# End of a mixture-of-experts layer: the last expert tile finished slot by slot and scattered to the outputs, token gathers without weights, their rows added by VectorE and GpSimd

## The chip, the core and the metric

The kernel runs on one core of a Trainium2 chip. TensorE (PE) multiplies matrices, VectorE (DVE), ScalarE (ACT) and GpSimd (POOL) do the rest, SyncE (SP) issues most loads and stores. An SBUF tile has 128 partitions. The metric is the device time of one execution in microseconds; the number to forecast is the median over runs of the changed kernel.

## The reference, cut to what matters

One transformer layer and a final norm are computed for 512 sample tokens and 128 prompt tokens, width 1024. All that the change touches is the second half of the layer, a mixture of 16 experts of which each token uses two:

```python
top_v, top_i = lax.top_k(masked, TOP_K)              # two experts of a token
wts = top_v / jnp.sum(top_v, axis=-1, keepdims=True)
hid = silu(h @ w_gate[e]) * (h @ w_up[e])            # for each expert e
moe = sum over the two experts of wts * (hid @ w_down[e])
x = x + gate2 * moe                                  # gate2 differs for prompt and sample
y = rms(x, final_norm_g)                             # y_prompt (128 rows), y_sample (512 rows)
```

## The kernel before

The 640 tokens are five tiles of 128 rows: tiles 0 to 3 sample, tile 4 prompt (`NT = 5`). Up to some 940 us the kernel does the token mixing and the router; from there to 1256 us the experts.

The experts run over 13 slot tiles of 128 rows (`NTILES = 13`). The groups "SQSQSQS" stand for a single expert in one tile (S) and four experts in three tiles, 96 slots of one and 32 of another (Q). GpSimd scatters each token's normalised row to the slots of its two experts in DRAM (`scratch_x`, L2829), loads the rows of each slot tile back (L2854 to L2858), PE transposes them and multiplies by the gate, up and down weights that SP streams through a ring, DVE multiplies the down result by the gate of the residual (`slot_out`, L2456 and L2462), and ACT stores the slot rows to `scratch_out`. `MOE_STEPS` is the written order of the steps rows, gate, up, turn and down of the 13 tiles; each engine walks through it, and semaphores (`up_full`, `down_half0`, ...) tie the engines together.

Slot tiles 0 to 11 go back through DRAM: when tile 11 is stored, GpSimd issues ten indirect gathers (L2900), two rows for each token, and DVE adds them with their routing weights, `combine(t)` (L2504). Slot tile 12 stays on the chip: its rows are multiplied by weighted selector matrices, made by DVE (`last_tile_rows`) and turned by PE (`turn_last`, L1162), in 20 matmuls (L1180), and DVE adds the sums to the residual, `add_last(t)` (L2509). Then ACT squares the five tiles (L1713), DVE works out five inverse roots in one sequence of small instructions (L2599, L1735 to L1740), scales the five tiles (L2603), and SP stores them (L1367).

`general_passes` (L465) is a branch on each engine for tokens that found no slot; with these inputs it isn't taken. Before, it stands ahead of the final norm. Line L2906 is the end of the program: a `DRAIN` on every engine and a barrier.

Of the kernel before, what the change touches and what calls it, by code (L numbers as in the profile page):

```python
# [12 lines left out]
P = 128  # L13
# [19 lines left out]
CAP, CAP_SMALL = 128, 96  # L33
PASSES = -(-(T - CAP_SMALL) // CAP)
# [12 lines left out]
def build(nc, a, STOP=99):  # L47
# [199 lines left out]
    NROWS = r.take(NT, D)  # L247
# [44 lines left out]
    WP, WPG = r.take(2, NT), r.take(2, NT)  # L292
# [5 lines left out]
    LAST_AT = r.take(NT, 2)  # L298
# [4 lines left out]
    ROWS2 = r.take(2, D)  # L303
    ROWS_END = r.at
# [21 lines left out]
    TURNED = Region(AQK_AT + 4096 + D).take(NT, P)  # L326
    LAST = Region(ROWS_END).take(4, P)
    LAST = [LAST[:, t, :] for t in range(4)] + [Region(AQK_AT + 4096 + D + NT * P).take(P)]
    assert ROWS_END + 4 * P == 4 * T and AQK_AT + 4096 + D + (NT + 1) * P <= 21248
    SQ_DUMP = [THB.rearrange("p b c -> p (b c)"), ROWS2[:, 1, :]]  # L330
    FG = COLS[:, 2].rearrange("p k c -> p (k c)")
    GATED = COLS[:, 3].rearrange("p k c -> p (k c)")
    FROM, PAST_96 = KM[:, 7, 1:1 + NTILES], KM[:, 7, 14:15]
# [63 lines left out]
    t_combined, t_sq = (sem(n) for n in ("tile_combined", "final_squares"))  # L397
    last_known, last_turned, last_kept = sem("last_tile_rows_known"), sem("last_tile_rows_turned"), sem("last_tile_rows_kept")
    last_gated, last_full, sq_again = sem("last_tile_gated"), sem("last_tile_spread"), sem("final_squares_again")
    fin_in, fin_ready = sem("final_gain_in"), sem("final_rows_ready")  # L400
# [61 lines left out]
    def general_passes(eng, one_pass, afterwards=None):  # L462

        most = most_of[eng] if eng in most_of else most_known(eng)
        with eng.If(most > 0):  # L465
            eng.sem_inc(joined, 1)
# [83 lines left out]
    scratch_x = nc.dram_tensor("scratch_x", (SPARE + 2 * NT * P, D), F32).ap()  # L550
# [42 lines left out]
    LAST_TURN, SPREAD_BANK = 6, (0, 2, 5, 0, 2)  # L593
# [31 lines left out]
    def _(pe):  # L625
# [530 lines left out]
        def turn_last():  # L1156

            pe.wait_ge(last_known, 1)
            pe.wait_ge(col_d, LAST_TURN + 1)
            pe.wait_ge(col_a, LAST_TURN + 1)  # L1160
            for t in range(NT):
                last = nc.tensor.transpose(banks[:, t // 3, P * (t % 3):P * (t % 3) + P], LAST[t], ident[:])  # L1162
            last.then_inc(last_turned, 1)

        for kind, t in MOE_STEPS:
            if (kind, t) == ("rows", LAST_TURN + 1):
                pe.wait_ge(last_kept, 1)
            steps[kind](t)
            if (kind, t) == ("rows", LAST_TURN):
                turn_last()  # L1170

        for t in range(NT):
            if t == 2:
                pe.wait_ge(out_d, NTILES)
                pe.wait_ge(out_a, NTILES)
            if t >= 3:
                pe.wait_ge(t_combined, t - 2)
            for half in range(2):
                pe.wait_ge(last_gated, half + 1)
                last = mm(banks[:, SPREAD_BANK[t] + half, :], TURNED[:, t, :], GATED[:, 512 * half:512 * half + 512], start=True, stop=True)  # L1180
            last.then_inc(last_full, 1)

# [53 lines left out]
    def _(sp):  # L1236
# [126 lines left out]
        general_passes(sp, sp_pass)  # L1363
        for t in range(NT):
            sp.wait_ge(fin_ready, t + 1)
            dst = a["y_sample"][0, P * t:P * (t + 1), :] if t < NS else a["y_prompt"][0]
            sp.dma_start(dst, X2[:, t, :]).then_inc(out_done, 16)  # L1367
        sp.wait_ge(out_done, 16 * NT)
# [3 lines left out]
    def _(act):  # L1372
# [300 lines left out]
        for kind, t in MOE_STEPS:  # L1673
            steps[kind](t)

# [33 lines left out]
        def squares_of_all(signal):  # L1709
            for t in range(NT):  # L1710
                if signal is t_sq:
                    act.wait_ge(t_combined, t + 1)
                A(SQ_DUMP[t % 2], X2[:, t, :], ACT.Square, accum_out=small[:, t:t + 1]).then_inc(signal, 1)  # L1713
                if t >= 1:
                    act.wait_ge(signal, t)
            act.wait_ge(signal, NT)

        def squares_again():
            act.wait_ge(combined, NT * PASSES)
            squares_of_all(sq_again)  # L1720

        squares_of_all(t_sq)
# [4 lines left out]
    def _(dve):  # L1727
# [496 lines left out]
        def normed(t):  # L2224
            s, h = 0 if t < NS else 1, NROWS[:, t, :]
# [64 lines left out]
        def choose_second(part):  # L2290
# [9 lines left out]
            dve.sem_inc(routing, 1)  # L2300

        c_spare = ROUTE[:, 18:20, :].rearrange("p a b -> p (a b)").rearrange("p (t k) -> p t k", t=NT)

        def places(part):
# [19 lines left out]
            done(stt(CIDX[:, lo:hi, :], pf, SPARE_ROW, spare, ALU.add, ALU.add))  # L2324
            dve.sem_inc(routing, 1)
# [9 lines left out]
        def expert_order(counts):  # L2335
# [10 lines left out]
            dve.sem_inc(routing, 1)  # L2346

        def slots_of_choices():
# [13 lines left out]
            for k, m_ in enumerate((M1, M2)):  # L2362
# [61 lines left out]
        def slot_columns(t):  # L2424
            dve.wait_ge(row_t, t + 1)
# [11 lines left out]
        def slot_up(t):  # L2437
            u = unit_of["up", t]
            dve.wait_ge(gu_free, u)
            dve.wait_ge(gu_full, u + 1)  # L2440
            tt(HID[:, t % 3, :], HID[:, t % 3, :], banks[:, (2, 3, 7)[u % 3], :], ALU.mult).then_inc(gu_free, 1)
# [4 lines left out]
        def slot_out(t):  # L2446
# [3 lines left out]
            for half, (full, emptied) in enumerate(((dn0, out_d), (dn1, out_a))):  # L2450
                ns = slice(512 * half, 512 * half + 512)
                if t == NTILES - 1:
                    combine(1 + half)
                dve.wait_ge(full, n + 1)
                if t == NTILES - 1:
                    tt(GATED[:, ns], banks[:, 5 + half, :], GAIN[:, ns], ALU.mult).then_inc(last_gated, 1)  # L2456
                    dve.wait_ge(last_gated, half + 1)
                    dve.sem_inc(emptied, 1)
                    continue
# [5 lines left out]
        def prompt_rows():  # L2465
# [6 lines left out]
            fours = lambda x: x.rearrange("p (g j) -> p g j", j=4)  # L2472
            done(cp(fours(BOUND[:, 0:12])[:, :, 0], SAMPLES[:, 0:3]))
            done(cp(BOUND[:, 12:13], SAMPLES[:, 3:4]))
            quads, owner = fours(BOUND[:, 0:12])[:, :, 1:4], fours(SAMPLES[:, 4:16])
            done(cp(quads, owner[:, :, 0:3]))
            done(tt(BEYOND, owner[:, :, 3:4].broadcast_to([P, 3, 3]), quads, ALU.subtract))
            done(stt(quads, BEYOND, PAST_96, quads, ALU.mult, ALU.add))
# [3 lines left out]
        def last_tile_rows():  # L2482

            for t in (0, 1, 2, 4, 3):
                other = TURNED[:, 3, :] if t == 3 else LAST[3]
                going(ts(LAST[t], PLACES, LAST_AT[:, t, 0:1], WP[:, 0, t:t + 1], ALU.is_equal, ALU.mult))
                done(ts(other, PLACES, LAST_AT[:, t, 1:2], WP[:, 1, t:t + 1], ALU.is_equal, ALU.mult))
                done(tt(LAST[t], LAST[t], other, ALU.add))
            dve.sem_inc(last_known, 1)

        def keep_last():

            dve.wait_ge(last_turned, 1)
            for bank, ts_ in enumerate((slice(0, 3), slice(3, NT))):
                n = ts_.stop - ts_.start
                going(cp(TURNED[:, ts_, :], banks[:, bank, 0:P * n].rearrange("p (a b) -> p a b", a=n)))
            dve.wait_ge(dve_step, steps_so_far())
            dve.sem_inc(last_kept, 1)

        def combine(t):  # L2500
            dve.wait_ge(t_y_in[t], 32)
            for k in range(2):
                y = YR_P[:, k, :] if t == NT - 1 else YR[:, t, k, :]
                done(stt(X2[:, t, :], y, WP[:, k, t:t + 1], X2[:, t, :], ALU.mult, ALU.add))  # L2504

        def add_last(t):
            dve.wait_ge(last_full, t + 1)
            b = SPREAD_BANK[t]
            done(tt(X2[:, t, :], X2[:, t, :], banks[:, b:b + 2, :].rearrange("p b c -> p (b c)"), ALU.add))  # L2509
            dve.sem_inc(t_combined, 1)  # L2510

        steps = dict(rows=slot_columns, gate=slot_gate, up=slot_up, turn=lambda t: None, down=slot_out)
        for kind, t in MOE_STEPS:
# [3 lines left out]
            if (kind, t) == ("up", 0):  # L2517
                prompt_rows()
            if (kind, t) == ("up", 2):
                last_tile_rows()  # L2520
            if (kind, t) == ("rows", LAST_TURN + 1):
                most_of[dve] = most_known(dve)
            if (kind, t) == ("gate", NTILES - 1):
                slot_gain(t)
                combine(0)
            if (kind, t) == ("rows", LAST_TURN):
                keep_last()
        add_last(0)
        combine(3)
        add_last(1)  # L2530
        combine(4)
# [436 lines left out]
```

## Time and profile before

| what | us |
|---|---|
| median of 3 runs (1289.39 to 1293.4) | 1292.4 |
| the profiled execution | 1289.23 |
| its span | 1287.5 |
| PE busy | 1197.3 (93%) |
| DVE busy | 547.4 (43%) |
| POOL busy | 221.2 (17%) |
| ACT busy | 217.6 (17%) |

PE is the busy engine over the whole span, and the page's slices show the DMA engines full in the expert stage. Neither tells what limits the last 40 us: there PE runs dry, and times are read from the timeline of each engine. A number in brackets behind a row is the idle time of the engine before it and what ended it.

### The profile page before, as it was taken

What the parts mean: (1) busy time and instruction counts of PE and PEld (TensorE: products, weight loads), DVE (VectorE), ACT (ScalarE), POOL (GpSimd) and SP (SyncE); (2) the same over time, 40 slices, a digit from 0 to 9 for tenths busy, and PEclk for the clock granted to TensorE, in tenths of its full rate; (3) what the DMA queues carried; (4) which work ended last, traced back from release to release, by engine and by line L of the source; (5) the groups of instructions that cost most, each with busy time, mean ns of one, the idle gap of its engine ahead of it and who ended that gap; (6) DMA issues with size and microseconds to landing.
All of it is one profiled execution on the core that took longest, in us unless ns stands there. A gap on an engine that the chain in (4) does not pass through costs nothing. (4 is left out here: it accounts for less than half of the span.)

```text
span 1287.5 us, 15066 instructions
## 1 busy us (share of the span) xinstructions
PE 1197.3 (93%) x5900; PEld 585.5 (45%) x5900; DVE 547.4 (43%) x1255; ACT 217.6 (17%) x533; POOL 221.2 (17%) x329
## 2 busy tenths in 40 slices
PE   3989999999988999999999999999879998999993
PEld 2446564464856544444444444445543343343331
DVE  5585728749445313323312322434781321121246
ACT  3121021103352222222210000101101000001001
POOL 3029100010089330000000123320120000000030
PEclk9899998999999999999999999999799998999997
DMA  9432410140310181101203467662189999999982
GB/s 322 165 127 22 88 66 21 66 66 1 131 52 21 66 306 53 66 3 63 66 0 132 163 215 273 206 251 84 46 306 362 401 372 370 388 372 388 399 305 85
DMA packets 94158, 221.73 MB, mean 172 GB/s; under 512 B 7464, under 2 KB 9272, under 8 KB 93568
## 3 DMA queue, kind: packets, MB, share of 16 engines
q1 hardware_dynamic: 78000, 173.37, 37.5%
q0 software_dynamic: 14128, 41.01, 10.6%
q10 hardware_dynamic: 1952, 6.31, 1.2%
q8 instruction: 49, 0.80, 0.3%
q14 instruction: 29, 0.24, 0.1%
HBM read 190.19 MB, written 28.38 MB: 170 GB/s over the span
## 5 line engine op out<-in xcount | busy, mean ns | idle before, releaser
L886 PE MATMUL banks<-wring,HT 128*128 128x512 f32 x480 | 216.6, 599 | 0.0
L1126 PE MATMUL banks<-REG 128*32 128x512 f32 x1008 | 177.3, 596 | 0.0
L673 PE MATMUL banks<-wring,HT 128*128 128x512 f32 (+1 forms) x400 | 159.7, 559 | 0.5 <-ACT REG L1442 0.5
L1019 PE MATMUL banks<-wring,REG 128*128 128x512 f32 x320 | 139.4, 594 | 1.5 <-DVEq L433 1.5
L886 PEld LDWEIGHTS banks<-wring,HT 128*128 128x128 f32 x480 | 88.1, 191 | 95.7 <-issue 93.3
L673 PEld LDWEIGHTS banks<-wring,HT 128*128 128x128 f32 x400 | 76.3, 193 | 78.4 <-issue 75.3
L1019 PEld LDWEIGHTS banks<-wring,REG 128*128 128x128 f32 x320 | 60.1, 190 | 78.2 <-issue 76.1
L1126 PE MATMUL banks<-wring,REG 128*32 128x512 f32 x432 | 80.8, 624 | 3.6 <-DMA REG<-w_gate 3.6
L1126 PEld LDWEIGHTS banks<-REG 128*32 128x32 f32 x1008 | 47.3, 110 | 67.1 <-issue 67.1
L1041 PE MATMUL banks<-wring,REG 128*128 128x512 f32 x160 | 69.7, 593 | 0.0
L2138 DVE TENSOR_REDUCE REG<-banks 128x1 f32<-128x640 f32 (+1 forms) x40 | 26.8, 712 | 72.5 <-PE banks L960 72.5
L649 PE MATMUL banks<-ident,REG 128*128 128x128 f32 x250 | 38.3, 308 | 20.5 <-ACT REG L1412 7.7
L1126 PE MATMUL banks<-HT,REG 128*32 128x512 f32 x288 | 56.5, 593 | 0.0
L2144 DVE COPY REG<-banks 128x640 f32<-128x640 f32 (+1 forms) x40 | 26.9, 713 | 54.3 <-PE banks L970 54.3
L649 PEld LDWEIGHTS banks<-ident,REG 128*128 128x128 f32 x250 | 32.2, 159 | 32.7 <-ACT REG L1412 7.9
L2435 DVE SCALAR_TENSOR_TENSOR REG<-HT,banks 128x512 f32<-128x512 f32 x13 | 8.9, 688 | 88.5 <-ACT HT L1655 88.3
L1041 PEld LDWEIGHTS banks<-wring,REG 128*128 128x128 f32 x160 | 30.0, 190 | 35.4 <-issue 35.4
L1512 ACT ACTIVATE REG<-banks 128x512 f32<-128x512 f32 x30 | 17.8, 595 | 158.8 <-PE banks L886 158.8
L1122 PE MATMUL banks<-REG 128*128 128x512 f32 x96 | 42.6, 597 | 1.4 <-ACT REG L1662 1.4
L2462 DVE TENSOR_TENSOR REG<-banks,REG 128x512 f32<-128x512 f32 x24 | 16.6, 692 | 58.0 <-PE banks L1126 32.7
L752 PE MATMUL banks<-wring,HT 128*128 128x512 f32 x80 | 39.6, 653 | 1.4 <-DVE HT L1906 1.4
L1126 PEld LDWEIGHTS banks<-wring,REG 128*32 128x32 f32 x432 | 21.2, 115 | 38.1 <-issue 38.1
(406 smaller groups left out, 1516.6 us busy)
## 6 DMA issues: line engine op xcount, KB each, us to landing
wring<-w_in SPq DMA_DIRECT2D x11, 2048.0 KB, 7.7
REG<-w_down SPq DMA_DIRECT2D x10, 2048.0 KB, 18.1
REG<-w_gate SPq DMA_DIRECT2D x9, 2048.0 KB, 24.1
HT<-w_ada SPq DMA_DIRECT2D x8, 2048.0 KB, 8.6
REG<-w_up SPq DMA_DIRECT2D x8, 2048.0 KB, 20.6
wring<-w_up SPq DMA_DIRECT2D x7, 2048.0 KB, 16.7
scratch_x<-REG POOLq DMA_DIRECT2D x17, 512.0 KB, 10.4
wring<-w_gate SPq DMA_DIRECT2D x4, 2048.0 KB, 17.7
```

The lines of the kernel that those rows point to most:

```text
L649: last = nc.tensor.transpose(out[:, P * j:P * j + P], src, ident[:])
L673: last = mm(out[:, 0:cols], HT[:, k, P * t:P * t + P], w[:, k, 0:cols], start=k == 0, stop=k == KD - 1)
L752: last = mm(outs[t], HT[:, k, P * t:P * t + P], w[:, k, :], start=k == 0, stop=k == KD - 1)
L886: last = mm(chan.bank(), HT[:, k, P * (i % NT):P * (i % NT) + P], gate[1][:, k, :], start=k == 0, stop=k == KD - 1)
L1019: last = mm(out, x[:, k, P * t:P * t + P], w[:, k, :], start=k == 0, stop=k == 3)
L1041: last = mm(out, MERT[:, k, P * t:P * t + P], out_w[n][1][:, k, :], start=k == 0, stop=k == KD - 1)
L1122: last = mm(out, columns(k), ws[0][:, k, cols], start=k == 0, stop=k == ks - 1)
L1126: last = mm(out[js, :], columns(k)[:, js], ws[j == 3][:, k, cols], start=k == 0, stop=k == ks - 1)
L1512: chan.give(A(TG[GATE_ORDER[i // NT]][:, i % NT, :], src, ACT.Tanh, scale=0.5))
L2138: V_.tensor_reduce(AMAX[:, half:half + 1], flat[:, 1024 * half:1024 * half + P * n], AX.X, ALU.max, negate=True).then_inc(s_max[half], 1)
L2144: cp(PT[half][:, 0:n, P * b:P * b + P], flat[:, 1024 * half:1024 * half + P * n].rearrange("p (c q) -> p c q", c=n)).then_inc(pt_ready[hal ...
L2462: done(tt(OUT[:, n % 2, ns], banks[:, 5 + half, :], GAIN[:, ns], ALU.mult))
```

## The change

Each row in `scratch_x` gets eight more words (`W = D + 8`): the token's number, its two places and its two probabilities. So a slot knows its token and its weight. DVE works out the weight for each slot tile (`slot_weights(t)`, six small instructions) and multiplies it into the hidden rows (`slot_up`). Rows that come back are already weighted.

ACT stores the residual of each token tile to DRAM right after its second norm's square (`scratch_residual`, five stores of 512 KB), and the two places of each token (`scratch_places`).

Slot tile 12 isn't spread over the tokens any more. GpSimd gathers, by the token number of each slot, the residual (L2998) and, with an indirect gather that adds to what is there, the token's row from its other expert (L3004). DVE adds the slot's own result (L2525): the 128 slots of tile 12 then hold 128 finished token rows, which get a root of their own and are scattered to the outputs (`y_prompt` L3017, `y_sample` L3023) over what the plain stores wrote for these tokens. So the scatter to `y_sample` waits until the four plain stores have landed (`out_done`). `y_prompt` is written by two scatters with no overlap, and by no plain store.

The ten token gathers stay (L3007), their rows are added without weights: tiles 0 to 3 by DVE (`add_gathered`, L2571, two adds of 128x1024 each), tile 4 by GpSimd (L3011). The final scaling is divided: GpSimd multiplies tiles 2 and 3 by the norm's gain (L3015) and ACT by the root, DVE does the others. The roots of tiles 0 to 3 and of the slot tile are one sequence (L2576 to L2582), that of tile 4 a second. The branch for tokens without a slot moves to the end of the program on all engines.

```diff
@@ PE: all that follows the steps goes
-            if (kind, t) == ("rows", LAST_TURN):
-                turn_last()
-        for t in range(NT):
-            for half in range(2):
-                pe.wait_ge(last_gated, half + 1)
-                last = mm(banks[:, SPREAD_BANK[t] + half, :], TURNED[:, t, :], GATED[...], start=True, stop=True)
@@ SP
-        general_passes(sp, sp_pass)
-        for t in range(NT):
-            sp.wait_ge(fin_ready, t + 1)
-            sp.dma_start(dst, X2[:, t, :]).then_inc(out_done, 16)
+        for t in range(NS):
+            if t in BY_SCALAR:
+                sp.wait_ge(xn_ready, NT + BY_SCALAR.index(t) + 1)
+            else:
+                sp.wait_ge(fin_ready, 1 + BY_VECTOR.index(t) + 1)
+            sp.dma_start(y_rows(t), FIN[t]).then_inc(out_done, 16)
+        general_passes(sp, sp_pass, rows_again_out)
+        sp.wait_ge(out_done, 16 * NS)
+        sp.wait_ge(last_out, 16 * 3)
@@ ACT
+            act.dma_start(scratch_x2[P * t:P * t + P, :], X2[:, t, :]).then_inc(x2_out, 16)
+        for t in range(3):
+            final_square(t)
+        last_square(0)
+        final_square(3)
+        last_square(1)
+        final_square(4)
+        final_scale(2)
+        final_scale(3)
@@ DVE
-            tt(HID[:, t % 3, :], HID[:, t % 3, :], banks[...], ALU.mult).then_inc(gu_free, 1)
+            stt(HID[:, t % 3, :], HID[:, t % 3, :], SLOT_W[:, t:t + 1], banks[...], ALU.mult, ALU.mult).then_inc(gu_free, 1)
-                    tt(GATED[:, ns], banks[:, 5 + half, :], GAIN[:, ns], ALU.mult).then_inc(last_gated, 1)
+                    if half == 0:
+                        dve.wait_ge(last_in, 32)
+                    done(tt(GATED[:, ns], banks[:, 5 + half, :], GAIN[:, ns], ALU.mult))
+                    tt(LAST_ROWS[:, ns], LAST_ROWS[:, ns], GATED[:, ns], ALU.add).then_inc(last_summed, 1)
+                    if half == 0:
+                        add_gathered(3)
+        dve.wait_ge(t_sq, 4)
+        dve.wait_ge(sq_ready, len(ROOT_PARTS) + NT + 2)
+        final_roots(0, LAST_SUM + 1)
+        scaled(LAST_FIN, LAST_ROWS, LAST_SUM)
+        for t in BY_VECTOR:
+            scaled(FIN[t], X2[:, t, :], t)
+        dve.wait_ge(t_sq, NT)
+        final_roots(SUM_AT[NT - 1], SUM_AT[NT - 1] + 1)
+        scaled(FIN[NT - 1], X2[:, NT - 1, :], SUM_AT[NT - 1])
@@ POOL, behind the row loads
+        pool.indirect_dma_start(LAST_PLACES, None, scratch_places, by_row(LAST_ID)).then_inc(pay_in, 16)
+        pool.wait_ge(dn1, NTILES - 2)
+        pool.indirect_dma_start(LAST_ROWS, None, scratch_x2, by_row(LAST_ID)).then_inc(last_in, 16)
+        pool.wait_ge(dn1, NTILES - 1)
...
+        pool.indirect_dma_start(LAST_ROWS, None, scratch_out, by_row(LAST_OTHER), compute_op=ALU.add).then_inc(last_in, 16)
...
+                pool.indirect_dma_start(GATHERED[t][k], None, scratch_out, by_row(CIDG[:, t, k:k + 1])).then_inc(t_y_in[t], 16)
+        pool.wait_ge(t_y_in[NT - 1], 32)
+        for k in range(2):
+            nc.gpsimd.tensor_tensor(X2[:, NT - 1, :], X2[:, NT - 1, :], GATHERED[NT - 1][k], ALU.add).then_inc(pool_step, 1)
+        for t in BY_SCALAR:
+            pool.wait_ge(t_combined, t + 1)
+            nc.gpsimd.tensor_tensor(FIN[t], X2[:, t, :], FG, ALU.mult).then_inc(pool_step, 1)
+        pool.wait_ge(fin_ready, 1)
+        pool.indirect_dma_start(a["y_prompt"][0], by_row(LAST_PROMPT), LAST_FIN, None, ...).then_inc(last_out, 16)
+        pool.wait_ge(fin_ready, 4)
+        pool.indirect_dma_start(a["y_prompt"][0], by_row(PROMPT_KEPT), FIN[NT - 1], None, ...).then_inc(last_out, 16)
+        pool.wait_ge(out_done, 16 * NS)
+        pool.indirect_dma_start(a["y_sample"][0], by_row(LAST_SAMPLE), LAST_FIN, None, ...).then_inc(last_out, 16)
```

The end of GpSimd's program before: the load of the last slot tile's rows, the ten gathers, and the branch.

```order
L2854 DMA REG<-scratch_x 128x1024
L2900 DMA REG<-scratch_out,sel 128x1024 x8
L2900 DMA HT<-scratch_out,sel 128x1024 x2
L460 TENSOR_LOAD sel
L460 ISA x2
L465 COMPARE_AND_BRANCH
```

The same place now (L3011 adds tile 4, L3015 is the gain of tiles 2 and 3).

```order
L2996 DMA small<-scratch_places,small 128x2
L2998 DMA REG<-scratch_residual,small 128x1024
L3004 DMA REG<-scratch_out,small 128x1024
L3007 DMA REG<-scratch_out,sel 128x1024 x8
L3007 DMA HT<-scratch_out,sel 128x1024 x2
L3011 TENSOR_TENSOR REG<-REG,HT 128x1024 x2
L3015 TENSOR_TENSOR REG<-REG 128x1024 x2
L3017 DMA y_prompt<-REG,small 128x1024
L3020 DMA y_prompt<-HT,small 128x1024
L3023 DMA y_sample<-REG,small 512x1024
L478 COMPARE_AND_BRANCH
```

GpSimd's last work was a gather that landed before the final norm; now it is a scatter that follows the plain stores, with four elementwise instructions and three gathers more ahead of it.

The end of DVE's program before (L2504 adds weighted gathered rows, L2456 is half of tile 12's result, L2509 adds the spread sums).

```order
L2444 SCALAR_TENSOR_TENSOR REG<-REG,sel 128x1024
L2504 SCALAR_TENSOR_TENSOR REG<-REG,sel 128x1024 x2
L2441 TENSOR_TENSOR REG<-REG,banks 128x512
L2504 SCALAR_TENSOR_TENSOR REG<-REG,sel 128x1024 x2
L2456 TENSOR_TENSOR REG<-banks,REG 128x512
L2504 SCALAR_TENSOR_TENSOR REG<-REG,sel 128x1024 x2
L2456 TENSOR_TENSOR REG<-banks,REG 128x512
L2509 TENSOR_TENSOR REG<-REG,banks 128x1024
L2504 SCALAR_TENSOR_TENSOR REG<-REG,sel 128x1024 x2
L2509 TENSOR_TENSOR REG<-REG,banks 128x1024
L2504 SCALAR_TENSOR_TENSOR REG<-HT,sel,REG 128x1024 x2
L2509 TENSOR_TENSOR REG<-REG,banks 128x1024 x3
```

The same place now (L2571 adds gathered rows, L2479 is `slot_up`, L2525 adds the slot's result to its token's row).

```order
L2511 SCALAR_TENSOR_TENSOR REG<-REG,sel 128x1024
L2571 TENSOR_TENSOR REG<-REG 128x1024 x2
L2479 SCALAR_TENSOR_TENSOR REG<-REG,small,banks 128x512
L2571 TENSOR_TENSOR REG<-REG 128x1024 x4
L2523 TENSOR_TENSOR REG<-banks,REG 128x512
L2525 TENSOR_TENSOR REG<-REG 128x512
L2571 TENSOR_TENSOR REG<-REG 128x1024 x2
L2523 TENSOR_TENSOR REG<-banks,REG 128x512
L2525 TENSOR_TENSOR REG<-REG 128x512
L2616 TENSOR_TENSOR small<-small 128x1
L2576 TENSOR_SCALAR small<-small 128x5
```

The roots (L2576) now follow tile 12's second half at once; the five additions from PSUM and the additions of tile 4 are no longer DVE's.

## Rows read from the trace of the kernel before

**Rows 1.** Stages: window, its length, busy us of PE, PEld, DVE, ACT, POOL (instructions), clock, DMA share, GB/s.
```profile
880.00:930.00 50.00, 45.56 (x179) 27.78 (x179) 30.70 (x101) 6.45 (x12) 1.68 (x3) 0.90 0.06 22
1100.00:1230.00 130.00, 129.31 (x1032) 45.37 (x1028) 27.88 (x36) 9.52 (x16) 2.56 (x5) 1.00 1.03 388
1256.00:1287.00 31.00, 9.61 (x22) 3.53 (x20) 20.95 (x30) 5.69 (x10) 0.00 (x0) 0.70 0.22 87
```
**Rows 2.** Chain that ended last, in order of time: start, us, what.
```profile
1271.82 1.90 issue
...
1274.71 1.42 issue
...
1277.94 1.29 DVE REG L2603
```
**Rows 3.** Timeline of DVE at the end: start, us, line, instruction, count, idle before.
```profile
1247.27 0.69 DVE L2441 TENSOR_TENSOR REG<-REG,banks 128x512 f32<-128x512 f32 x1 [0.27 <-PE banks L1122]
...
1256.64 0.69 DVE L2456 TENSOR_TENSOR REG<-banks,REG 128x512 f32<-128x512 f32 x1
...
1266.56 3.95 DVE L2509 TENSOR_TENSOR REG<-REG,banks 128x1024 f32<-128x1024 f32 x3
1273.72 0.17 DVE L2599 TENSOR_SCALAR small<-small 128x5 f32<-128x5 f32 x1 [3.21 <-issue]
...
1277.94 6.07 DVE L2603 SCALAR_TENSOR_TENSOR REG<-REG,small 128x1024 f32<-128x1024 f32 x5
```
**Rows 4.** Timeline of ACT: the last square.
```profile
1270.66 1.06 ACT L1713 ACTIVATE HT<-REG 128x1024 f32<-128x1024 f32 x1
```
**Rows 5.** Line L1367, the output stores: ns min/median/max, first and last start, then landing.
```profile
L1367 SPq DMA_DIRECT2D y_prompt<-REG x1: 332/332/332, 1284.0 to 1284.0; - x1
...
DMA to landing us min/median/max: 2.7/2.9/3.1
```
**Rows 6.** Timeline of PE: 16 of the 20 selector matmuls.
```profile
1256.32 7.33 PE L1180 MATMUL banks<-REG 128*128 128x512 f32 x16
```
**Rows 7.** Timeline of POOL: first, second and last of ten gathers.
```profile
1237.53 1.02 POOL L2900 DMA_INDIRECT REG<-scratch_out,sel  x1 [77.30 <-DMA scratch_out<-REG]
1238.86 0.96 POOL L2900 DMA_INDIRECT REG<-scratch_out,sel  x1 [0.30 <-issue]
...
1250.39 1.01 POOL L2900 DMA_INDIRECT HT<-scratch_out,sel  x1 [0.31 <-issue]
```
**Rows 8.** Line L2900: landing of the gathers.
```profile
DMA to landing us min/median/max: 4.2/6.4/6.9
```
**Rows 9.** Line L2906, the program's end.
```profile
L2906 POOLq DRAIN  x1: 10582/10582/10582, 1257.4 to 1257.4; - x1
...
L2906 ACTq DRAIN  x1: 81/81/81, 1273.1 to 1273.1; - x1
...
L2906 SPq COMPARE_BRANCH  x1: 38/38/38, 1287.1 to 1287.1; - x1
L2906 SPq DRAIN  x1: 13/13/13, 1287.3 to 1287.3; - x1
```
**Rows 10.** Timeline of DVE in the mixing stages, beside POOL.
```profile
408.72 4.27 DVE L2105 TENSOR_TENSOR REG<-REG 128x512 f32<-128x512 f32 x2 [0.24 <-DVE REG L2107]
...
432.51 1.06 DVE L1735 TENSOR_SCALAR REG<-REG 128x20 int32<-128x20 int32 x1
433.60 0.18 DVE L1737 TENSOR_TENSOR REG<-REG 128x20 f32<-128x20 f32 x1
```
**Rows 11.** Timeline of POOL in the same stretches.
```profile
409.47 1.28 POOL L2761 TENSOR_TENSOR REG<-REG 128x512 f32<-128x512 f32 x1
...
432.44 1.09 POOL L2765 TENSOR_TENSOR REG<-REG 128x512 f32<-128x512 f32 x1
```
**Rows 12.** Line L2829, the scatter of rows to the slots: landing.
```profile
DMA to landing us min/median/max: 3.3/4.0/10.7
```
**Rows 13.** Timeline of PE: its wait for weights in the expert stage.
```profile
1065.72 1.07 PE L1126 MATMUL banks<-wring,REG 128*32 128x512 f32 x3 [3.61 <-DMA REG<-w_gate]
```

More of the change, by code:

```diff
@@ L33 @@
 CAP, CAP_SMALL = 128, 96
+W = D + 8
+NOWHERE = 4096
 PASSES = -(-(T - CAP_SMALL) // CAP)
@@ L246, in build @@
     NROWS_AT = r.at
-    NROWS = r.take(NT, D)
+    NROWS = r.take(NT, W)
     LCOLS = r.take(2, KD, P)
@@ L2471, in prompt_rows @@
             red(SAMPLES, CMPA, ALU.add)
[L2472 to L2478, printed above, removed]
+            by_slot(BOUND, SAMPLES)
@@ L2491, in keep_last, with prompt_kept @@
[L2491 to L2500, printed above, removed]
+        def prompt_kept():
+            x, y = LAST_TMP[:, 0:1], LAST_TMP[:, 1:2]
+            done(tt(x, IN_LAST[:, NT - 1, 0:1], IN_LAST[:, NT - 1, 1:2], ALU.add))
+            done(ts(y, SPARE_ROW, -float(SPARE), None, ALU.add))
+            done(stt(PROMPT_KEPT, x, float(NOWHERE), y, ALU.mult, ALU.add))
@@ new lines, in last_tokens @@
+        def last_tokens():
+            number = PAY[:, NTILES - 1, 0:1]
+            x, y, z = (LAST_TMP[:, j:j + 1] for j in range(3))
+            dve.wait_ge(dve_step, steps_so_far())
+            going(ts(LAST_ID, number, -1.0, 0.0, ALU.add, ALU.max))
+            done(ts(x, number, 0.0, float(NOWHERE), ALU.is_equal, ALU.mult))
+            dve.sem_inc(last_known, 1)
+            done(stt(y, number, -1.0, x, ALU.add, ALU.add))
+            going(cp(LAST_SAMPLE, y))
+            done(ts(z, y, float(SAMPLE), 2.0 * NOWHERE, ALU.is_lt, ALU.mult))
+            done(stt(LAST_PROMPT, y, -float(SAMPLE), z, ALU.add, ALU.add))
@@ L2512, in _, with final_roots @@
-        steps = dict(rows=slot_columns, gate=slot_gate, up=slot_up, turn=lambda t: None, down=slot_out)
+                done(tt(X2[:, t, :], X2[:, t, :], GATHERED[t][k], ALU.add))
+            dve.sem_inc(t_combined, 1)
+        def final_roots(lo, hi):
+            mean, half, y, u = (small[:, b + lo:b + hi] for b in (8, 32, 16, 24))
+            done(ts(mean, small[:, lo:hi], 1.0 / D, EPS, ALU.mult, ALU.add))
+            done(ts(y.bitcast(I32), mean.bitcast(I32), -0.5, float(0x5f3759df), ALU.mult, ALU.add))
+            done(ts(half, mean, -0.5, None, ALU.mult))
+            for _ in range(3):
+                done(tt(u, y, y, ALU.mult))
+                done(tt(u, u, half, ALU.mult))
+                done(stt(y, u, 1.5, y, ALU.add, ALU.mult))
@@ L2513, in _ @@
+        steps = dict(rows=slot_columns, gate=slot_gate, up=lambda t: slot_up(t) if t else None, turn=lambda t: None, down=slot_out)
         for kind, t in MOE_STEPS:
@@ L2833, in _ @@
         nc.gpsimd.memset(PACE[:, 0:1], 0.0).then_inc(pool_step, 1)
-        pool.wait_ge(pool_step, 2)
+        pool.wait_ge(route_in, 64)
+        nc.gpsimd.memset(NROWS[:, :, D + 5:W], 0.0).then_inc(pool_step, 1)
+        for t in range(NT):
+            nc.gpsimd.tensor_scalar(NROWS[:, t, D:D + 1], SPARE_ROW, float(P * t + 1 - SPARE), None, ALU.add).then_inc(pool_step, 1)
+        pool.wait_ge(pool_step, POOL_STEPS)
         for t in range(4):
```

265 lines of the change are left out of this document (169 added, 96 removed).

## The prediction

> **What bounds the kernel now.** I read the stages first, then the chain that ended last, then the end of each engine's timeline, then the program's last line. The stages [rows 1] show two regimes. From 1100 to 1230 us PE is busy 129.3 of 130 us and the DMA engines are full (1.03, 388 GB/s): the expert stage is bound by PE and the weight stream, and small work on DVE or POOL is covered there. From 1256 us PE works 9.6 of 31 us at a DMA share of 0.22: a chain of dependent steps. It is this chain that the change rebuilds.
>
> Before, it runs so. Slot tile 12's second half is ready at 1257.33 (1256.64 + 0.69) [rows 3], 16 selector matmuls follow from 1256.32 on [rows 6], DVE's last additions end at 1270.51 (1266.56 + 3.95), the last square at 1271.7 [rows 4]. Then the branch: 1.90 us from 1271.82 to the first root instruction, and 1.42 us more in the middle of the sequence [rows 2], marked as issue. The roots end at 1277.9, five scalings take 6.07 us [rows 3], the last store is issued at 1284.03 and lands 3.1 us later [rows 5], and the span ends at 1287.5. The profiled execution takes 1289.23 us, 1.73 us over its span and 3.2 us under the median of 1292.4; I work out a difference on the span and add it to the median.
>
> **What goes.** The selector matmuls and their additions, DVE's 13.2 us from tile 12's second half to the last addition, and the branch's 1.90 + 1.42 us leave the path. That is some 16.5 us of the 30 behind 1257.3, and new steps take their place.
>
> **What is added early.** The extra DVE instructions for each slot tile are about seven of 0.17 us (as the small root instruction [rows 3]), 1.5 us for each tile, on an engine busy 27.9 of 130 us; they hide beside PE. The five residual stores fall where the DMA share is 0.06 [rows 1]: nothing. Rows of 1032 words move 0.8% more, and a small load is issued ahead of slot tile 2's rows (about 0.55 us on POOL). What comes later there is taken up in PE's 3.6 us wait for weights at 1062 [rows 13], unless the weights themselves come later: three small copies stand ahead of the order of the experts, 0.5 us. I take E = +0.7 us, with bounds of 0 and +2.5 (a scatter's slower landing, 4.0 against 3.3 us [rows 12], and all the small steps unhidden).
>
> **The gathers.** POOL issues the accumulating gather first, then the ten. They follow each other every 1.3 us (1237.53, 1238.86, ..., 1250.39) and land 4.2 to 6.9 us after issue [rows 7, 8]; in a full stretch their spacing in landing is nearer 1.4. The last lands some 1256.1 us (1250.39 + 5.7), no later than the drain's start at 1257.4 [rows 9]. No row shows an accumulating gather. Bounds: one gather's time (+1.3) and, if it reads its target as well and is paid three times, +4. I take +2.3, near the plain gather's row: tile 4's rows land at 1258.4. Tile 0's rows come 1.3 us later too, and DVE adds them ahead of the last `slot_up`; that instruction waited only 0.27 us for PE at 1247.27 [rows 3], so it comes about +1.0 us later (0 to +2.2), and PE's last down halves with it. Tile 12's second half is then ready at 1258.3.
>
> **DVE beside GpSimd.** This is the term that decides. At 432.51 a DVE instruction of 128x20 took 1.06 us while a POOL instruction of 1.09 us ran from 432.44 [rows 10, 11]; its like afterwards took 0.18. And two DVE additions of 128x512 with both inputs in SBUF took 4.27 us beside POOL's [rows 10, 11], where one of 128x1024 takes 1.29 alone [rows 2]. So each waits for the whole of the other's instruction, in turn.
>
> The changed kernel puts four POOL instructions of 128x1024 into just this stretch. One of 128x512 took 1.28 us [rows 11]; I estimate 2.35 for the double (bounds 2.0 and 2.55). From 1258.4: first add to 1260.8, DVE's last half addition in the gap (0.7), second add to 1263.8, tile 2's gain to 1266.3, tile 3's to 1268.8, one or two root instructions squeezed in at each seam. Some five of thirteen root instructions get in; the other eight or nine take 0.2 us each: roots at 1270.7, against 1277.9 before. Without the lock they would be done at 1262.6 (tile 12's squares, each half some 0.7) + 13 x 0.2 = 1265.2.
>
> The Trainium skill bears on this: "SBUF — State Buffer", section "SBUF: two separate sides", says that VectorE and GpSimd share a pair of ports as an exclusive lock, held for the whole instruction, if VectorE runs a two-port mode or has two SBUF inputs. The trace agrees (1.06 against 0.18 us), and without that rule the roots would come at 1265.2 instead of 1270.7.
>
> **Scalings, stores, scatters.** Three DVE scalings of 1.29 [rows 2] end at 1274.6; ACT has by then scaled tiles 2 and 3 (1.06 each [rows 4], from 1270.7). Second roots 12 x 0.2, tile 4's scaling 1.3: 1278.3. SP issues tile 1's store at 1274.6, those of tiles 2 and 3 behind it; 2.9 us to landing [rows 5] and 1.3 us for each further 512 KB at 390 GB/s [rows 1] give 1280.1. POOL, free from the prompt scatter (1278.3 + 1.0), waits for that and issues the last scatter from 1280.1 to 1281.1. It lands 3.3 us later at the least [rows 12].
>
> **The drain.** POOL's `DRAIN` at the end of the program took 10.58 us, from 1257.4, when all that it had issued had landed; ACT's took 0.08, SP's 0.01 [rows 9]. Before, it lay hidden beside the final norm. In the changed kernel POOL's last instruction is the last scatter, so the drain begins at 1281.3 and ends at 1291.9. I know no reason in the trace for its length. Bounds: 3.3 us (the scatter's own landing, no more) and 11 (grown with the DMAs issued). I take the row, 10.6.
>
> The Trainium skill says otherwise: "VectorE: DVE Perf Modes", section "The DRAIN you can't avoid", gives some 12 ns for the drains at the end on every engine. SP's 13 ns agree, POOL's 10582 ns don't; by the page the span would be that of the first rival below.
>
> **The sum.** 1281.3 + 10.6 + 0.2 (SP's last steps [rows 9]) + E 0.7 = 1292.8, against 1287.5: +5.3 us. On the median: **1297.7 us**. The new end wins 7.2 us up to the roots and loses it to two later stages, the scatter behind the plain stores and the drain behind the scatter.
>
> **Rivals.**
> 1. *The drain costs nothing there.* If its 10.58 us came from what DVE did beside it (DVE was busy nearly throughout), or from gathers long retired, the end is the last scatter: 1280.1 + 3.5 + 0.4 + 0.7 = 1284.7, that is -2.8 us, 1289.6. For it: every other engine's drain is under 0.1 us, but for DVE's wait for its own work. Against: nothing on POOL was open at 1257.4.
> 2. *Drain and no lock.* Roots at 1265.2, scalings to 1269.1, prompt scatter to 1274, last scatter to 1275, drain to 1285.8, +0.9: 1286.7, that is -0.8 us, 1291.6. Against: the rows of the lock.
> 3. *Neither.* Last scatter issued at 1274, lands 1277.5, +1.1: 1278.6, -8.9 us, 1283.5. This is the faster side: it decides if POOL's drain falls to the scatter's own landing and the additions don't meet.
> 4. *The forecast and a slow accumulating gather.* +4 instead of +2.3, E = 2.5 and the late `slot_up` at 2.2: some +9 us, 1301.
>
> That the change doesn't do what it says I hold for unlikely: the order of both engines is plain.
>
> **How the numbers follow.** Forecast 0.45, rivals 0.25, 0.08, 0.13 and 0.09 in their order. The likeliest case by itself: 1294 to 1301 (drain 8 to 11, the four POOL instructions 8 to 10.2). Measured noise is 0.3%, 3.9 us: faster is below 1288.5, slower above 1296.3. A quarter of the forecast's chance lies under 1296.3, so slower is 0.34 + 0.09 = 0.43; faster is rival 3 and the lower part of rival 1, 0.13 + 0.07 = 0.20; the rest, 0.37, is no change. The range from 1286 to 1301 leaves out most of rival 3 and the upper half of rival 4, under 0.2.
>
> **What would show it.** In the changed profile: POOL's drain as the last long row and its length; POOL's four additions and products of 128x1024 near 2.35 us, back to back; DVE root instructions of 1 to 2 us between them, then of 0.17; first root's end at 1270.7; no issue gap of 1.4 to 1.9 us in the roots; the accumulating gather's landing; PE's end at 1257 to 1258. A drain under 4 us, or roots by 1266, makes the forecast wrong on the fast side; PE waits that are longer by over 2 us before 1240 us on the slow one.

## The result, and the profile after

The changed kernel takes 1301.9 us, the median of four runs (1301.4 to 1303.6), against 1291.7 of the kernel before, now of four runs too; the ratio is 1.0081, its 95% interval 1.0064 to 1.0098. It is slower by 10.2 us (0.8%); 5.3 were forecast, and the time lies 0.9 us above the range.

The two profiled spans differ by more, 1300.7 against 1287.5 us, and part of that is chance: an ACT instruction at 907.41 us in the one stands at 910.75 in the other, and 3.2 of these 3.3 us are there at 614 us, ahead of the first changed instruction. So I measure the end from a mark that both have, the last slot tile's gate activation on ACT:

```profile
1240.30 0.60 ACT L1655 ACTIVATE HT<-banks 128x512 f32<-128x512 f32 x1 [13.20 <-PE banks L1122]
```

```profile
1244.79 0.60 ACT L1661 ACTIVATE HT<-banks 128x512 f32<-128x512 f32 x1 [13.20 <-PE banks L1140]
```

From the mark to the end of the span there are 47.2 us before and 55.9 after: the end alone costs 8.7 us more. The expert stage adds 1.15 (4.49 at the mark less 3.34 at 907 us).

GpSimd's timeline after (start, us, line, instruction, idle before), which answers to [rows 7]:

```profile
1233.73 1.92 POOL L2998 DMA_INDIRECT REG<-scratch_residual,small  x1 [0.31 <-issue]
1243.73 1.63 POOL L3004 DMA_INDIRECT REG<-scratch_out,small  x1 [8.08 <-DMA scratch_out<-REG]
1245.66 1.00 POOL L3007 DMA_INDIRECT REG<-scratch_out,sel  x1 [0.31 <-issue]
...
1258.54 0.95 POOL L3007 DMA_INDIRECT HT<-scratch_out,sel  x1 [0.30 <-issue]
1266.30 6.18 POOL L3011 TENSOR_TENSOR REG<-REG,HT 128x1024 f32<-128x1024 f32 x2 [6.81 <-DMA HT<-scratch_out,sel]
1272.56 4.65 POOL L3015 TENSOR_TENSOR REG<-REG 128x1024 f32<-128x1024 f32 x2
1281.34 1.24 POOL L3017 DMA_INDIRECT y_prompt<-REG,small  x1 [4.13 <-DVE REG L2612]
1287.21 0.99 POOL L3020 DMA_INDIRECT y_prompt<-HT,small  x1 [4.63 <-DVE HT L2612]
1290.30 0.97 POOL L3023 DMA_INDIRECT y_sample<-REG,small  x1 [2.10 <-issue]
```

Three things are to be seen. The last gather keeps GpSimd waiting until 1266.3, 21.5 us behind the mark; it landed 21.4 us behind it, and 15.8 before. The four elementwise instructions take 10.8 us, one behind the other. And the last scatter is issued 1.3 us after the stores that it waits for have landed (GpSimd leaves that wait at 1289.0, row of its line below).

The same stretch on DVE, answering to [rows 3]:

```profile
1252.81 2.49 DVE L2571 TENSOR_TENSOR REG<-REG 128x1024 f32<-128x1024 f32 x2 [5.51 <-DMA REG<-scratch_out,sel]
1255.52 0.75 DVE L2479 SCALAR_TENSOR_TENSOR REG<-REG,small,banks 128x512 f32<-128x512 f32 x1 [0.23 <-DVE REG L2571]
...
1263.60 0.69 DVE L2523 TENSOR_TENSOR REG<-banks,REG 128x512 f32<-128x512 f32 x1 [2.29 <-PE banks L1140]
...
1268.51 1.77 DVE L2525 TENSOR_TENSOR REG<-REG 128x512 f32<-128x512 f32 x1
1271.23 1.26 DVE L2616 TENSOR_TENSOR small<-small 128x1 f32<-128x1 f32 x1 [0.95 <-ACT REG L1739]
1272.53 0.17 DVE L2576 TENSOR_SCALAR small<-small 128x5 f32<-128x5 f32 x1
1272.74 2.20 DVE L2577 TENSOR_SCALAR small<-small 128x5 int32<-128x5 int32 x1
1274.97 2.26 DVE L2578 TENSOR_SCALAR small<-small 128x5 f32<-128x5 f32 x1
1277.27 0.17 DVE L2580 TENSOR_TENSOR small<-small 128x5 f32<-128x5 f32 x1
...
1279.19 3.68 DVE L2612 SCALAR_TENSOR_TENSOR REG<-REG,small 128x1024 f32<-128x1024 f32 x3 [0.16 <-DVE small L2582]
```

Root instructions of 2.2 us stand between others of 0.17, and end where a GpSimd instruction ends: 1277.23 is 1272.56 + 4.65, to 0.02 us. The two issue gaps of [rows 2] are gone. And `slot_up` stands behind the additions of tile 0's rows; PE waits 4.7 us for it, 0.9 before. The turn and the down product of slot tile 12 on PE, before and after:

```profile
1248.01 0.66 PE L1143 MATMUL banks<-ident,REG 128*128 128x128 f32 x4 [0.88 <-DVE REG L2441]
1249.35 7.13 PE L1122 MATMUL banks<-REG 128*128 128x512 f32 x16 [0.69 <-ACT REG L1662]
```

```profile
1256.32 1.11 PE L1161 MATMUL banks<-ident,REG 128*128 128x128 f32 x4 [4.71 <-DVE REG L2479]
1258.12 8.87 PE L1140 MATMUL banks<-REG 128*128 128x512 f32 x16 [0.69 <-ACT REG L1668]
```

The 16 matmuls take 8.9 us instead of 7.1. What differs is the granted clock (third number from the end of these rows, before and after): 1.00 before and 0.50 now, that is 1.2 instead of 2.4 GHz, behind the 4.7 us in which PE waited.

```profile
1248.00:1253.00 5.00, 4.30 (x13) 2.15 (x14) 2.55 (x2) 0.60 (x1) 2.98 (x2) 1.00 1.01 400
```

```profile
1256.00:1261.00 5.00, 3.99 (x8) 2.04 (x9) 4.79 (x5) 2.67 (x5) 2.88 (x3) 0.50 1.02 393
```

So DVE takes the first half of slot tile 12 (L2523) 18.8 us behind the mark. Before it was 12.9:

```profile
1253.16 0.69 DVE L2456 TENSOR_TENSOR REG<-banks,REG 128x512 f32<-128x512 f32 x1 [2.57 <-PE banks L1122]
```

The program's last lines, answering to [rows 9]:

```profile
L3023 POOLq MOVE  x1: 29/29/29, 1289.0 to 1289.0; - x1
L3023 POOL DMA_INDIRECT y_sample<-REG,small x1: 966/966/966, 1290.3 to 1290.3; - x1
```

```profile
L3041 POOLq DRAIN  x1: 9838/9838/9838, 1290.6 to 1290.6; - x1
L3041 SPq COMPARE_BRANCH  x1: 38/38/38, 1294.0 to 1294.0; - x1
L3041 SPq DRAIN  x1: 13/13/13, 1294.1 to 1294.1; - x1
```

SP has seen every output land at 1294.0; the drain holds the program for 6.3 us more.

### The profile page after: what moved, and what is told of

Same layout as the page of the kernel before. It is cut to its first block, busy times and chain, and to the rows that moved or that the text cites. A ratio compares the mean times of both kernels' runs of the same rounds, so it can differ in the third digit from the quotient of the medians.

```text
span 1300.7 us, 15153 instructions
## 1 busy us (share of the span) xinstructions
PE 1191.9 (92%) x5875; PEld 584.1 (45%) x5875; DVE 557.3 (43%) x1352; ACT 221.3 (17%) x539; POOL 243.7 (19%) x346
## 4 chain that ended last, share of the span: by engine, by line
PE 75%; DMA 8%; DVE 8%; POOL 4%; ACT 2%; issue 2%; SPq 0%; DVEq 0%; POOLq 0%; ACTq 0%
PE banks L904 15%; PE banks L1144 15%; PE banks L1037 10%; PE banks L691 8%; PE banks L1059 5%; PE banks L1140 3%; PE banks L770 3%; PE banks L978 2%; DMA REG<-w_gate 2%; PE banks L667 2%; PE banks L677 2%; DMA REG<-REG 2%; PE banks L1000 1%; PE banks L988 1%; PE banks L861 1%
## 5 line engine op out<-in xcount | busy, mean ns | idle before, releaser
L1059 PEld LDWEIGHTS banks<-wring,REG 128*128 128x128 f32 x160 | 29.9, 190 | 35.4 <-issue 35.4
L1517 ACT ACTIVATE REG<-banks 128x512 f32<-128x512 f32 x30 | 17.8, 596 | 159.6 <-PE banks L904 159.6
L2954 POOL DMA_DIRECT2D REG<-scratch_x x9 | 4.7, 521 | 190.5 <-issue 180.6
## 6 DMA issues: line engine op xcount, KB each, us to landing
scratch_x<-REG POOLq DMA_DIRECT2D x17, 516.0 KB, 10.5
```

What stands on the lines that cost most here:

```text
L1059: last = mm(out, MERT[:, k, P * t:P * t + P], out_w[n][1][:, k, :], start=k == 0, stop=k == KD - 1)
```

## The experiments

A version's gain is the difference of two medians, of 4 to 12 runs but for two versions that ran once. The intervals of the three edits that gain 2.3 to 3.3 us overlap with that of the changed kernel (1.0064 to 1.0098): by the times alone these gains aren't clear of the noise, and what carries them is the profile behind the mark.

**The drain.** First, the changed kernel without GpSimd's drain.

```diff
-    block = ctx.enter_context(nc.Block())
+    block = ctx.enter_context(nc.Block(no_gpsimd_drain=True))
```

> The changed kernel without GpSimd's drain at the end of the program (the end barrier stays). Theory (the drain is a fixed cost of some 10 us that now stands last): the span ends when the last scatter has landed and SP has seen it, so 1300.5 - 1294.1 = 6.4 us less, about 1295.5 us, still 3 to 4 us over the kernel before. Rival (the drain only covers the time in which the scatter and the end of the program settle): under 1 us less, about 1301.

Measured: 1294.98 us, 6.95 less than the changed kernel; 1.0026 of the kernel before (1.0015 to 1.0037). So the exposed drain, 6.3 us in the profile, is some 7 of the 10.2 us by which the change lost.

Second, the drain of the kernel before, made late: GpSimd waits for the stores, and does nothing else.

```diff
         general_passes(pool, pool_pass)
+        pool.wait_ge(out_done, 16 * NT)
```

> The kernel before, but GpSimd waits for the five output stores before it ends; it issues no DMA there, and VectorE is idle by then. Theory (fixed cost at the end of a program in which GpSimd issued DMAs): the drain takes 10 to 10.6 us again from 1287.2 on, the span grows by 10 to 11 us, about 1302 us. Rival (the 10.6 us before came from VectorE's work beside it, or from gathers that had only just landed): the drain takes under 1 us and the time stays within 1 us of 1291.7.

Measured: 1300.9 us in a single run, 9.6 over the median of the kernel before. DVE was idle and the last gather 30 us old, and yet:

```profile
L2907 POOLq DRAIN  x1: 10530/10530/10530, 1288.4 to 1288.4; - x1
```

So neither DVE nor fresh transfers of GpSimd make its length. Third, the same with one more drain where GpSimd is idle:

```diff
+        pool.drain()
         general_passes(pool, pool_pass)
         pool.wait_ge(out_done, 16 * NT)
```

> The kernel of the second experiment (GpSimd waits for the five output stores before it ends) with one more drain on GpSimd, right behind the landing of its last gather at some 1257 us. Theory A (the drain works off what GpSimd's DMAs have left since the last drain): the first takes 10.5 us, hidden as before, the second under 1 us, and the time is back at 1291 to 1292. Theory B (each drain has its price on GpSimd, whatever came before): the second takes 10 us again, 1301.

Measured: 1291.6 us in a single run. The early drain and the late one:

```profile
L2904 POOLq DRAIN  x1: 10526/10526/10526, 1259.1 to 1259.1; - x1
```

```profile
L2908 POOLq DRAIN  x1: 44/44/44, 1289.6 to 1289.6; - x1
```

10.5 us, then 0.04. It isn't a price of the first drain of an execution either: one stands at the start of the program, before GpSimd has issued any transfer, and is short.

```profile
L2959 POOLq DRAIN  x1: 184/184/184, 0.5 to 0.5; - x1
```

This fits a drain that works off, once, something that GpSimd's earlier instructions left; what that is, the trace doesn't show.

**VectorE beside GpSimd.** GpSimd's four instructions are left out, DVE does their work.

```diff
+        add_gathered(NT - 1)                      # DVE, behind the last half of slot tile 12
...
-            nc.gpsimd.tensor_tensor(X2[:, NT - 1, :], X2[:, NT - 1, :], GATHERED[NT - 1][k], ALU.add)
-            nc.gpsimd.tensor_tensor(FIN[t], X2[:, t, :], FG, ALU.mult)
...
-        final_scale(2)
-        final_scale(3)
...
-    BY_SCALAR, BY_VECTOR = (2, 3), (0, 1)
+    BY_SCALAR, BY_VECTOR = (), (0, 1, 2, 3)
```

> The changed kernel with GpSimd's four elementwise instructions gone: VectorE adds tile 4's rows (2 x 1.25 us) behind the last half of slot tile 12, and scales tiles 2 and 3 itself (2 x 1.29 us) where ACT and GpSimd did; drain as in the changed kernel. Theory (VectorE and GpSimd shut each other out): no root instruction over 0.2 us, roots end at 1274.4 instead of 1279.0, last y_sample store issued at 1281 instead of 1283.8, time 2.5 to 3 us less, about 1299. Rival (no lock, VectorE's work merely adds up): 3 to 5 us more, about 1306.

Measured: 1299.6 us, 2.3 less by the medians (interval 1.0042 to 1.0090), with 5 us more work on DVE. The same root instructions now:

```profile
1269.76 0.16 DVE L2612 TENSOR_TENSOR small<-small 128x1 f32<-128x1 f32 x1 [0.25 <-DVE REG L2566]
1269.95 0.17 DVE L2571 TENSOR_SCALAR small<-small 128x5 f32<-128x5 f32 x1
...
1272.49 6.07 DVE L2608 SCALAR_TENSOR_TENSOR REG<-REG,small 128x1024 f32<-128x1024 f32 x5 [0.16 <-DVE small L2577]
```

None takes over 0.2 us; the roots are done 29.9 us behind the mark (1272.33 - 1242.48) instead of 34.3, though the first half of slot tile 12 came as late as in the changed kernel (19.0 against 18.8). The last instruction in the span is still the drain, so this gain is apart from the first.

**The gathers and the order before them.** Tile 0's additions moved behind the last `slot_up`:

```diff
             if (kind, t) == ("gate", NTILES - 1):
                 slot_gain(t)
-                add_gathered(0)
             if (kind, t) == ("up", NTILES - 1):
+                add_gathered(0)
```

> The changed kernel with tile 0's additions on VectorE moved behind the last slot_up, which in the changed kernel waits for their gathers (TensorE idle 4.7 us). Theory (the end is set by the last gather's landing at 1266.2 and GpSimd's additions after it, not by TensorE): TensorE's last halves come 3.5 to 4 us earlier, but the time falls by under 1.5 us, to 1300.5 to 1302. Rival (TensorE's delay is on the path): 3.5 to 4 us less, about 1298.

Measured: 1299.6 us, 2.4 less by the medians (1.0045 to 1.0078), between the two expectations, which both fail. PE's wait fell to 1.0 us. DVE took the first half some 2.5 us earlier, 16.4 us behind the mark, and not 3.8, because it was still adding tile 2's rows (second row); the roots were done some 2.5 us earlier too, 31.8 instead of 34.3. GpSimd's additions began 18.8 us behind the mark instead of 21.5:

```profile
1242.63 0.60 ACT L1661 ACTIVATE HT<-banks 128x512 f32<-128x512 f32 x1 [13.20 <-PE banks L1140]
```

```profile
1258.98 0.69 DVE L2523 TENSOR_TENSOR REG<-banks,REG 128x512 f32<-128x512 f32 x1 [0.22 <-DVE REG L2571]
```

```profile
1253.89 1.04 POOL L3007 DMA_INDIRECT HT<-scratch_out,sel  x1 [0.30 <-issue]
1261.42 2.43 POOL L3011 TENSOR_TENSOR REG<-REG,HT 128x1024 f32<-128x1024 f32 x1 [6.48 <-DMA HT<-scratch_out,sel]
```

Of these last 2.7 us, 0.9 were there when the first token gather was issued, before the edit can act.

Without the accumulating gather (its `indirect_dma_start` and the wait for it):

> The changed kernel without the accumulating gather: the rows of slot tile 12 lack their token's other expert. Theory (that gather is on the path: it delays ten token gathers by its 1.93 us on GpSimd, the last slot_up waits for the first two of them, and GpSimd's additions for the last): each landing 1.9 to 3 us earlier, TensorE's wait before the last turn 4.7 to 2.8 us, time 2 to 3.5 us less, about 1299. Rival (the gathers wait for the store of tile 11 and for DMA engines that are full anyway): under 0.7 us less.

Measured: 1298.6 us, 3.3 less by the medians (1.0034 to 1.0079), as the theory has it; PE's wait 2.5 us, the first half 15.8 us behind the mark, GpSimd's additions 19.1 (1261.30 - 1242.19).

Without the residual gather too:

> The changed kernel without both gathers for slot tile 12 (the residual by token and the accumulating one); its slots hold only twice their own result. Theory (the residual's 512 KB travel beside the store of tile 11, which landed 4.3 us after issue instead of 2.6 and which the token gathers wait for): the store lands in 2.6 to 3 us again, the token gathers start 1 to 2 us earlier than without the accumulating gather alone, time 1 to 2 us under that kernel (1298.6), about 1297. Rival (the store is late for the weights' sake, whatever GpSimd gathers): landing 4 us, time 1298 to 1299.

Measured: 1296.7 us, 1.9 less than without the accumulating gather alone by the medians, with intervals that overlap (1.0023 to 1.0048 against 1.0034 to 1.0079); in the two profiles the end behind the mark is 0.5 us shorter (53.2 against 53.7), additions 17.8 us behind the mark (1260.23 - 1242.45). The time is as the theory says, its reason isn't: the store of tile 11, the first number of these rows (changed kernel, without both gathers, kernel before; 4.6 without the one), landed in

```profile
DMA to landing us min/median/max: 4.3/7.2/8.6
```

```profile
DMA to landing us min/median/max: 3.8/7.1/8.1
```

```profile
DMA to landing us min/median/max: 2.6/7.2/10.2
```

In the profiles of all eight versions that have the residual gather it landed in 3.4 to 4.6 us, so the 3.8 without it show no effect. Why this store is 0.8 to 2.0 us later than before stays open, and a price of the residual gather isn't shown.

**What sets the roots.** The five versions with GpSimd's four instructions differ in when tile 4's rows land and in when DVE gets the first half of slot tile 12. Us behind each one's mark:

| version | GpSimd's additions begin | first half on DVE | first roots done | from first half to roots |
|---|---|---|---|---|
| changed kernel | 21.5 | 18.8 | 34.3 | 15.44 |
| without the end drain | 20.0 | 19.1 | 34.6 | 15.51 |
| tile 0's additions later | 18.8 | 16.4 | 31.8 | 15.45 |
| without the accumulating gather | 19.1 | 15.8 | 31.2 | 15.43 |
| without both gathers | 17.8 | 15.4 | 30.8 | 15.45 |

The roots follow the first half by the same 15.4 to 15.5 us, and not GpSimd's additions: without the end drain these began 1.5 us earlier than in the changed kernel, and the roots were done 0.4 later. Wherever GpSimd's four instructions fall in this stretch, they hold up DVE for the same time: in the changed kernel L2525, L2616, L2577 and L2578 take 6.3 us more together than their like where VectorE does GpSimd's work, and in each of the other four versions the sum is 6.3 us again, in part on other instructions. So the path of the changed kernel comes through the first gathers, `slot_up` and PE. Its chain that ended last shows the same and has no row of L3011 or L3015:

```profile
1238.59 4.32 DMA scratch_out<-REG
...
1243.73 1.63 POOL REG L3004
...
1246.97 5.74 DMA REG<-scratch_out,sel
...
1252.81 1.24 DVE REG L2571
1254.07 1.24 DVE REG L2571
...
1258.12 5.45 PE banks L1140 x8
```

**All repairs together.** No end drain, VectorE for GpSimd, tile 0's additions later, and

```diff
-        pool.indirect_dma_start(LAST_ROWS, None, scratch_out, by_row(LAST_OTHER), compute_op=ALU.add)
         for t in range(NT): ...                   # the ten token gathers
+        pool.indirect_dma_start(LAST_ROWS, None, scratch_out, by_row(LAST_OTHER), compute_op=ALU.add)
...
-        final_roots(0, LAST_SUM + 1)              # and a second sequence for tile 4
+        final_roots(0, SUM_AT[NT - 1] + 1)
```

As the accumulating gather comes last, DVE adds tile 12's own result behind all token rows.

> The changed kernel with all repairs: no drain at the end, VectorE instead of GpSimd's four elementwise instructions, tile 0's additions behind the last slot_up, the accumulating gather behind the ten token gathers, and one sequence of roots for the six rows of sums. Theory: the four costs add up and hide nothing from one another but some 2 us; last additions by 1263, roots by 1267, last scaling 1274.5, last scatter landed at 1281 to 1282 of a span that had 1300.7: some 1284 us (1281 to 1287), 4 to 10 us under the kernel before. Rival (the path through the scatter behind the plain stores is the limit whatever comes before): 1290 to 1292, no better than the kernel before.

Measured: 1287.06 us, 0.9965 of the kernel before (0.9948 to 0.9982): better than before, by less than expected. DVE's last additions end 23.8 us behind the mark (1267.7), where 1263 was expected: with all additions on one engine, DVE is busy with hardly a gap from 1259.5 to 1267.7.

Then DVE scales tiles 0 to 3 ahead of the slot tile's rows, so that the plain stores start earlier:

```diff
-        scaled(LAST_FIN, LAST_ROWS, LAST_SUM)
         for t in BY_VECTOR:
             scaled(FIN[t], X2[:, t, :], t)
+        scaled(LAST_FIN, LAST_ROWS, LAST_SUM)
```

> The version with all repairs, and VectorE scales tiles 0 to 3 first and the slot tile's rows behind them. Theory (the last scatter waits for the landing of the plain stores, which were issued one scaling of 1.28 us later than they could be): last store landed 1.3 us earlier, last scatter issued some 1.2 us earlier, time 1.0 to 1.3 us less than with all repairs (1287.1), about 1286. Rival (the prompt scatters ahead of it on GpSimd end at 1280.8 and set its start anyway): no change, 1287.

Measured: 1285.26 us, 0.9957 of the kernel before (0.9943 to 0.9971), the lowest median of all. By the medians it is 1.8 us under the version with all repairs, by the ratios 1.0 (1.0 to 1.3 expected), with intervals that overlap; behind the mark the last scatter is issued 1.2 us earlier, as expected (37.7 against 38.9). The scatter now follows the prompt scatters, 0.5 us behind them:

```profile
1278.08 0.99 POOL L3005 DMA_INDIRECT y_prompt<-HT,small  x1 [0.30 <-issue]
1279.59 0.97 POOL L3008 DMA_INDIRECT y_sample<-REG,small  x1 [0.53 <-issue]
```

Last, all repairs with the drain left at the end, and an early drain behind the accumulating gather:

> The version with all repairs, but with the drain at the end of the program left in, and one more drain on GpSimd in its idle time behind the accumulating gather (from 1257 us on). Theory (a drain works off what the DMAs since the last one have left): the early one takes some 10 us, hidden before GpSimd's first scatter at 1273.9; the one at the end takes little more than the last scatter's landing, 3 to 4 us, time within 1 us of 1287.1. Rival (a drain behind scatters has its full price): 10 us at the end, some 6 us more, 1293.

Measured: 1286.8 us, as without the drain (1287.1). The early drain and the one at the end:

```profile
L3001 POOLq DRAIN  x1: 21161/21161/21161, 1247.6 to 1247.6; - x1
```

```profile
L3027 POOLq DRAIN  x1: 3090/3090/3090, 1282.7 to 1282.7; - x1
```

The first is recorded from the time when the gathers were still being issued; it ends at 1268.7, 11.6 us behind the last gather's issue (1255.33 + 1.75) and 5 us before GpSimd's next work. The second ends 0.2 us behind the last scatter's landing. So an early drain where GpSimd idles does what leaving it out does.

## Why the prediction failed

Three parts of its mechanism held: DVE's instructions shut out by GpSimd's (2.20 and 2.26 us), the scatter behind the stores, the drain behind the scatter. The path into them didn't. The first rival (a drain that costs nothing) is refuted by the drain of 9.84 us and the first two experiments, the second and third (no lock) by the long root instructions and by their absence where VectorE does GpSimd's work. The fourth rival, the forecast with slow gathers, gave 1301, and is the nearest. Step by step, counted from the mark (predicted without E):

| step | predicted | measured |
|---|---|---|
| first half of slot tile 12 on DVE (12.9 before) | 13.9 | 18.8 |
| tile 4's rows there, GpSimd adds | 18.1 | 21.5 |
| first roots done | 30.4 | 34.3 |
| third scaling done | 34.3 | 38.1 |
| last scatter issued | 39.8 | 45.5 |
| drain done | 51.6 | 55.6 |

**The step that failed is "The gathers", and in it the late `slot_up`.** The prediction has `slot_up`, and PE's last halves with it, come +1.0 us later (0 to +2.2), and lets the roots wait for tile 4's rows and GpSimd's four instructions. DVE got the first half some 6 us later than before, and it was this that the roots followed, in all five versions. Of the 6 us, 3.8 are `slot_up`'s (10.7 instead of 7.0 us behind the mark), and 2.2 are PE's, whose turn and first matmuls ran at the granted clock of 0.50 after the wait; this fall of the clock isn't in the prediction.

The two gathers that `slot_up` waits for had landed 3.9 us later (7.9 instead of 4.0): 1.7 from the store of tile 11 in front of them (4.3 us to landing instead of 2.6), for which the prediction has nothing; 1.9 from the accumulating gather (1243.73 to 1245.66), where it has 1.3; 0.3 from the gathers themselves. Without the accumulating gather the first half comes 3.0 us earlier, and with tile 0's additions behind `slot_up` some 2.5, and the roots with it each time.

**Tile 4's landing**, +2.3 with bounds of 1.3 and 4, was missed too: 5.5 later in the changed kernel's profile (21.4 against 15.8), and 4.1 and 4.2 in those without the end drain and with VectorE for GpSimd, which have the same gathers. In none of the five versions was it what the roots followed; whether it would have been with the halves on time isn't shown.

**DVE beside GpSimd** was sized well: GpSimd's four instructions took 10.8 us for 10.4, and DVE lost 6.3 us to them, where the prediction has 5.5 (roots at 1270.7 instead of 1265.2).

**Scalings, stores, scatters** lost 1.9 us more: 0.6 in the landing of the stores, and 1.3 between that landing and the scatter's issue, which I had as nothing and whose cause the trace doesn't show. **The drain** was 1.7 us cheaper to the path than I had it: it starts 0.3 us after the scatter is issued and not behind it, and took 9.84 us instead of 10.6.

**What is added early**, E = 0.7 (0 to 2.5): 1.15 in the profile, and 0.8 to 3.4 in the eight experiments on the changed kernel (ACT's instruction at 907 us against the mark), 0.2 and 1.3 in the two on the kernel before. The mean of the nine, 1.4, less that of three of the kernel before, 0.5, gives 0.9: well sized, though single profiles scatter by more than it.

Counted: 3.9 (roots) - 0.1 (three scalings) + 1.9 - 1.7 makes 4.0 us at the end, and E another 0.2 to 0.5. That is 4.2 to 4.5 of the 4.9 us between 5.3 and 10.2; the rest is within the ratio's interval (8 to 13 us).

The Trainium skill ("VectorE: DVE Perf Modes", section "The DRAIN you can't avoid"), weighed in the prediction, gives about 12 ns for the drains that the runtime puts at a program's start and end on all engines. GpSimd's 9838 ns don't refute it: that drain belongs to the kernel's own block, and the first experiment leaves it out by an argument of the block. The prediction read the page too widely.

## What to carry to other kernels

Look at the program's last line before moving work of GpSimd to the end: a drain that was hidden was paid in full here behind a late scatter, and an early drain in idle time, or none where semaphores cover every transfer, took it away. Elementwise work on GpSimd isn't free beside a chain of small instructions on VectorE; here VectorE did all of it sooner alone. When transfers are added in front of a queue of gathers, count every one of them, and follow which instruction of which engine waits for the first and which for the last; here the first ones set the end. A wait of PE can cost more than its length: here the matmuls behind it ran at the lower granted clock.

## What the runs showed of the hardware that was not expected

GpSimd's drain took 10.5 us whether it began 1 or 30 us after its last transfer, 9.8 to 11.2 us behind the last scatter in the five versions that end so, 0.04 us when another had run before it, and 0.18 us at the program's start. A wait of GpSimd for a semaphore and the indirect DMA behind it lay 1.3 us apart (1289.0 to 1290.3).

Some token gathers took 1.4 to 2.0 us to issue instead of 0.94. In all twelve profiles (120 gathers) these are gathers that start while DVE is inside an instruction of 128x1024 with both inputs in SBUF; they take longer by what is left of that instruction, less 0.12 to 0.14 us. The gather at 1256.41 in the changed kernel took 1.82 us with 1.01 us of such an addition left, the one at 1253.89 with tile 0's additions moved 1.04 us with 0.23 left. Beside an instruction with an input in PSUM none took over 1.0 us.
